# Second conditioning vector loaded as rows, and the stages beside it reordered, in a two-block network on one core

## The chip, the core and the metric

One NeuronCore of a Trainium2 chip runs the whole network in one launch. The metric is the device time of that launch in microseconds, of which three runs of the kernel before are shown, with their median.

## The reference, cut to what matters

Sequence length 512, width 1024, float32. Each of the two blocks has two layers. What the change touches:

```python
# conditioning: every norm is modulated by columns of a matrix-vector product
s_lat = silu(c);    sh, sc, gt = split(s_lat @ w_mod[i] + b_mod[i], 3)      # first block
c_act = silu(c_2);  mod = c_act @ w_ada[i] + b_ada[i]                       # second block
h = rms(x, g) * (1 + sc) + sh

# layer 1: convolution mixer
a, b, g = split(h @ cv_w_in); y = depthwise31(a * sigmoid(b)) + cv_db
x = x + gt * ((silu(layernorm(y)) * silu(g)) @ cv_w_out)

# layer 2: pool mixer
v, g = split(h @ pl_w_in); p = window_mean(v, w) - v        # w = 2, 4, 8, 16 by group
x = x + gt * (((p @ w_grp) * scale * silu(g)) @ pl_w_out)

# second block: fourier mixer, swiglu, retention (4 heads), swiglu, a last norm
```

## The kernel before, in words

Activations lie transposed: 8 chunks of 128 features (partitions) by 512 tokens. A product is a sum of output tiles of 128 by 512, one PSUM bank each, and four banks (`bank`, `SLOTS = 4`) are used in turn. Float32 accuracy comes from splitting both sides in a high and a low part in a fast format: `three` (lines 1518 to 1522) issues hi x hi, hi x lo and lo x hi, so one tile over 8 chunks is 24 matmuls.

Weights come in units of 128x1024. SyncE loads a unit to `w_raw` (4 slots), ScalarE writes its high part (`refill`, line 566), GpSimd writes `w_lo = w_raw - w_hi` (line 479), and TensorE may start the unit. A slot is filled again when TensorE has used it. ScalarE's `refill` stands in its program behind the work that empties the bank of the tile before, so a late bank is a late weight unit.

The conditioning vectors are matrix-vector products on VectorE: the silu of the vector stands in `c_all` (128x1024 in PSUM, each row the whole vector), and every block of 128 output columns is one multiply-and-reduce of a 128x1024 weight block with it (`sum_blocks`, line 1054, four blocks a group, `end_mods` at line 1062 copies the four sums). Groups are loaded to a ring of four places by SyncE (`mods`), whose order by hand with the weight loads is the order of the queue. `c_all` is built by `c_diagonal` (line 1067, eight diagonal blocks on VectorE) and `spread_c` (line 1637, eight float32 ones-products on TensorE), once for `c` at the start, and once for `c_2` behind the second four tiles of `pl_v`. Groups 4 to 11 belong to the first vector, 12 and later ones to the second.

The stages that the change touches:

- First norm (lines 1145 to 1155): per chunk VectorE does two sums (line 1114) and `first_lo` (line 1131). ScalarE writes the modulated chunk to `ps_stat` or `ps_bc` (line 677) and its high part (line 679). The products `x * rb` are GpSimd's (line 487).
- Convolution: VectorE does most taps; TensorE does some of the last two chunks', then the mean of the layer norm as ones-products (line 1704), then the last four tiles of `cv_g`.
- Layer norm: per chunk VectorE scales (line 1228), ScalarE applies the silu in place in `cv_acc` (line 746), VectorE multiplies by the gate (line 1233), ScalarE takes the high part (line 610) and VectorE the low part (line 1078).
- `out` on VectorE (line 1080) ends each mixer: per tile `x = x + gate * bank` (line 1100), the sum of squares for the next norm (line 996), and some groups of sums ahead of or between tiles; `prepare` (lines 976, 978) makes the next norm's factors before the tile `DC - 2`. TensorE's side of the norm is `stat` and `spread_by_halves` (lines 1583, 1607).
- `pl_grp`: VectorE multiplies the grouped product by scale and gate into `z_buf` (line 1285), ScalarE takes the high part into `h_hi`, VectorE the low part (line 1078). Four groups of sums (12 to 15) and `prepare(2)` stand ahead of it on VectorE.

## Time and profile before

| | us |
|---|---|
| median of 3 runs (lowest, highest) | 1668.54 (1668.02, 1669.42) |
| the profiled execution, its own time | 1666.55 |
| its span, first to last instruction | 1664.8 |
| TensorE busy in the span | 1630.5 (98%) |
| GpSimd, VectorE, ScalarE busy | 729.3, 823.1, 579.0 |
| granted TensorE clock, mean | 0.995 |

A busy TensorE in this profile is counted from modelled ends of matmuls, which overlap: a matmul is shown as 0.39 us long and the next one starts 0.23 us after it. The time between the starts is therefore the better measure of what a wait cost. All other numbers are as the profiler took them.

### The profile page before, as it was taken

How to read it: one execution, taken by the hardware profiler on the slowest of the kernel's cores; microseconds unless marked ns; L12 is line 12 of the kernel's file. 1: busy time of each engine (PE TensorE's matmuls, PEld its weight loads, DVE VectorE, ACT ScalarE, POOL GpSimd, SP SyncE). 2: the span in 40 equal slices, each digit the busy share in tenths (PEclk: the TensorE clock that was granted, in tenths of full speed). 3: DMA queues.
4: the chain of work that ended last, by engine and by line, in shares of the span. 5: the costliest groups of instructions: out<-in, count | busy, mean ns of one | idle time of the engine just before them, and what ended most of it. 6: DMA issues, size and time to landing. Idle time of an engine off the chain costs nothing.

```text
span 1664.8 us, 21014 instructions
## 1 busy us (share of the span) xinstructions
PE 1630.5 (98%) x7254; PEld 1323.2 (79%) x7254; DVE 823.1 (49%) x1265; ACT 579.0 (35%) x790; POOL 729.3 (44%) x344
## 2 busy tenths in 40 slices
PE   8999999999999999999999999999999999999998
PEld 6785778878778888888878888888888888888886
DVE  7899888887575343433365171451625311111114
ACT  5434434334434322222243332333333431222233
POOL 4899134443244444444444244333424344444442
PEclk9999999999999999999999999999999999999999
DMA  9351266384575555554442222222212222322221
GB/s 384 115 208 63 89 229 235 115 301 139 190 253 185 194 202 189 196 196 167 169 168 89 77 98 89 76 76 86 89 63 89 89 90 100 101 91 99 91 77 60
DMA packets 65442, 233.71 MB, mean 140 GB/s; under 512 B 7264, under 2 KB 7264, under 8 KB 65120
## 3 DMA queue, kind: packets, MB, share of 16 engines
q1 hardware_dynamic: 65376, 232.82, 39.9%
q8 instruction: 42, 0.69, 0.2%
q14 instruction: 24, 0.20, 0.0%
HBM read 230.69 MB, written 2.10 MB: 140 GB/s over the span
## 4 chain that ended last, share of the span: by engine, by line
issue 54%; POOL 24%; PE 9%; DVE 7%; ACT 1%; DMA 1%; DVEq 1%; POOLq 1%; ACTq 0%
POOL w_lo L479 23%; PE bank L1520 2%; PE bank L1521 2%; PE bank L1522 2%; DVE mods_ring L1054 1%; DMA mods_ring<-w_mods_in 1%; DVE ps_stat L1175 1%; DVE ps_bc L1175 1%; DVEq L1198 1%; PE bank L1551 1%; PE bank L1555 1%; PE bank L1552 1%; DVE z_buf L1233 1%; PE ps_stat L1583 0%; DVE x L1100 0%
## 5 line engine op out<-in xcount | busy, mean ns | idle before, releaser
L479 POOL TENSOR_TENSOR w_lo<-w_raw,w_hi 128x1024 fp32r<-128x1024 f32 x268 | 644.6, 2410 | 885.0 <-ACT w_hi L566 874.4
L1520 PE MATMUL bank<-h_hi,w_hi 128*128 128x512 f32 x1240 | 485.1, 391 | 1.4 <-DVE h_lo L1131 1.3
L1522 PE MATMUL bank<-h_hi,w_lo 128*128 128x512 f32 x1240 | 482.7, 389 | 0.0
L1521 PE MATMUL bank<-h_lo,w_hi 128*128 128x512 f32 x1240 | 482.6, 389 | 0.0
L566 ACT ACTIVATE w_hi<-w_raw 128x1024 fp32r<-128x1024 f32 x264 | 277.8, 1052 | 253.5 <-PE bank L1522 248.0
L1520 PEld LDWEIGHTS bank<-h_hi,w_hi 128*128 128x128 f32 x1240 | 232.8, 188 | 52.1 <-ACT h_hi L679 1.7
L1521 PEld LDWEIGHTS bank<-h_lo,w_hi 128*128 128x128 f32 x1240 | 232.8, 188 | 48.9 <-issue 1.0
L1522 PEld LDWEIGHTS bank<-h_hi,w_lo 128*128 128x128 f32 x1240 | 232.8, 188 | 48.7
L1520 PE MATMUL bank<-f_hi,w_hi 128*128 128x512 f32 x472 | 185.3, 393 | 7.2 <-POOL w_lo L479 6.0
L1521 PE MATMUL bank<-f_lo,w_hi 128*128 128x512 f32 x472 | 185.1, 392 | 0.0
L1522 PE MATMUL bank<-f_hi,w_lo 128*128 128x512 f32 x472 | 183.7, 389 | 0.0
L1352 DVE TENSOR_TENSOR z_buf<-bank,s_buf 128x512 f32<-128x512 f32 x44 | 30.4, 692 | 304.5 <-PE bank L1522 304.5
L1054 DVE CUSTOM_DVE_ANT_0 mods_ring<-mods_ring,c_all 128x1024 f32<-128x1024 f32 x144 | 168.2, 1216 | 7.9 <-DMA mods_ring<-w_mods_in 7.6
L610 ACT ACTIVATE f_hi<-z_buf 128x512 fp32r<-128x512 f32 (+1 forms) x96 | 60.1, 631 | 237.5 <-DVE z_buf L1352 190.9
L1100 DVE SCALAR_TENSOR_TENSOR x<-bank,mod,x 128x512 f32<-128x512 f32 x80 | 58.3, 730 | 157.3 <-PE bank L1522 155.3
L1078 DVE TENSOR_TENSOR f_lo<-z_buf,f_hi 128x512 fp32r<-128x512 f32 (+1 forms) x96 | 85.2, 887 | 69.9 <-ACT f_hi L610 68.7
L1520 PEld LDWEIGHTS bank<-f_hi,w_hi 128*128 128x128 f32 x472 | 88.7, 188 | 29.9 <-POOL w_lo L479 7.7
L1522 PEld LDWEIGHTS bank<-f_hi,w_lo 128*128 128x128 f32 x472 | 88.6, 188 | 19.6
L1521 PEld LDWEIGHTS bank<-f_lo,w_hi 128*128 128x128 f32 x472 | 88.6, 188 | 19.0 <-issue 0.2
L575 ACT ACTIVATE sq<-x 128x512 f32<-128x512 f32 x43 | 27.2, 632 | 136.1 <-DVE x L1100 136.1
L840 ACT ACTIVATE s_buf<-bank 128x512 f32<-128x512 f32 x44 | 26.3, 598 | 105.2 <-PE bank L1522 104.8
L1175 DVE SCALAR_TENSOR_TENSOR ps_bc<-cv_y,vec,ps_bc 128x512 f32<-128x512 f32 x84 | 62.9, 749 | 0.0
(264 smaller groups left out, 1864.5 us busy)
## 6 DMA issues: line engine op xcount, KB each, us to landing
mods_ring<-w_mods_in SPq DMA_DIRECT2D x152, 512.0 KB, 6.3
w_raw<-ff_in_in SPq DMA_DIRECT2D x88, 512.0 KB, 3.5
w_raw<-ret_in SPq DMA_DIRECT2D x64, 512.0 KB, 3.5
w_raw<-ff_out_in SPq DMA_DIRECT2D x32, 512.0 KB, 3.5
w_raw<-cv_ab_in SPq DMA_DIRECT2D x16, 512.0 KB, 6.0
w_raw<-ff_tail_in SPq DMA_DIRECT2D x16, 384.0 KB, 3.0
w_raw<-cv_g_in SPq DMA_DIRECT2D x8, 512.0 KB, 3.5
w_raw<-cv_out_in SPq DMA_DIRECT2D x8, 512.0 KB, 3.4
```

Of the source, the lines that this page charges most:

```text
L479: pool.tensor_tensor(w_lo[:, s, :], w_raw[:, s, :], w_hi[:, s, :].bitcast(F32), ALU.subtract).then_inc(lo_done, 1)
L566: act.activation(w_hi[:, u % SLOTS, :], w_raw[:, u % SLOTS, :], ACT.Copy).then_inc(hi_done, 1)
L575: act.activation(sq[:], src, ACT.Square).then_inc(sq_ready, 1)
L610: act.activation(dst, z_buf[:, q, :], ACT.Copy).then_inc(zh_ready, 1)
L1054: v.tensor_tensor_reduce(out=mods_ring[:, s, :], in0=mods_ring[:, s, :], in1=c_all[:], scale=1.0, scalar=0.0, op0=ALU.mult, op1=ALU.add, a ...
L1078: v.tensor_tensor(dst, z_buf[:, q, :], hi, ALU.subtract).then_inc(zl_ready, 1)
L1100: v.scalar_tensor_tensor(x[:, j, cols], bank[j % SLOTS][:, cols], gate(n, j), x[:, j, cols], ALU.mult, ALU.add).then_inc(left[j % SLOTS], 1)
L1175: v.scalar_tensor_tensor(acc[q][:] if out is None else out, y, weight, acc[q][:], ALU.mult, ALU.add).then_inc(tap_done, 1)
L1352: v.tensor_tensor(z_buf[:, q, :], bank[2 * q + 1][:], s_buf[:, q, :], ALU.mult).then_inc(left[2 * q + 1], 1)
L1520: pe.matmul(out, w_h, m_h, start=start, stop=False)
L1521: pe.matmul(out, w_h, m_l, start=False, stop=False)
L1522: return pe.matmul(out, w_l, m_h, start=False, stop=stop)
```

## The change

- The second vector comes from memory as 128 equal rows (`c_rows`, one DMA into `m_buf`, queued behind group 11). ScalarE writes its silu to `c_all` in two halves, ahead of the fifth pooled chunk's high part. The diagonals, the ones-products and the silu of `c_2` at the start go.
- First norm: from chunk 4 on, the modulated chunk goes to `m_buf` and GpSimd takes its low part.
- Mean of the layer norm: the first 3 chunks (9 matmuls) of the last tile of `cv_g` run ahead of its last two ones-products.
- Layer norm: the silu goes to `ps_stat`, one buffer, and waits for the product of the chunk before.
- Only the edges of `pl_v` are zeroed.
- `out` does its sums behind tiles, by a list of blocks per tile, and `prepare` before the last tile.
- `pl_grp`: the product is written to `ps_bc` and `ps_stat` in turn; three groups of sums stay ahead of it, and group 15 and `prepare(2)` go behind it.
- Group 22 is loaded and summed inside the first swiglu.

```diff
@@ SyncE
             mods(11)
+            sp.wait_ge(hl_ready, 2 * DC)
+            sp.wait_ge(hh_ready, 2 * DC)
+            sp.dma_start(c_rows, t["c_rows"]).then_inc(rows_in, 16)
             four(later("pl_g", 0), t["pl_g"], 0)
...
@@ GpSimd, first norm
+            for c in range(BY_POOL, DC):
+                pool.wait_ge(hh_ready, c + 1)
+                pool.wait_ge(hl_ready, c)
+                pool.tensor_tensor(h_lo[:, c, :], m_buf[:, c % 2, :], h_hi[:, c, :].bitcast(F32),
+                                   ALU.subtract).then_inc(hl_ready, 1)
...
@@ ScalarE
-            act.activation(c_2[:], vec[:, V_C + DC:V_C + 2 * DC], ACT.Silu)
...
-                m = (ps_stat, ps_bc)[c % 2]
+                m = (ps_stat[:], ps_bc[:])[c % 2] if c < BY_POOL else m_buf[:, c % 2, :]
...
-                    act.activation(cv_acc[:, c, :], cv_acc[:, c, :], ACT.Silu, bias=vec[:, V_LNB + c:V_LNB + c + 1],
+                    if c:
+                        act.wait_ge(z_ready, ZR0["cv"] + c)
+                    act.activation(ps_stat[:], cv_acc[:, c, :], ACT.Silu, bias=vec[:, V_LNB + c:V_LNB + c + 1],
...
             for j in range(DC):
+                if j == POOLED:
+                    act.wait_ge(rows_in, 16)
+                    act.wait_ge(msum_copied, 12 - G_START)
+                    for b in range(2):
+                        act.activation(c_all[:, b * T:(b + 1) * T], c_rows[:, b * T:(b + 1) * T],
+                                       ACT.Silu).then_inc(rows_done, 1)
                 act.wait_ge(z_ready, ZR0["pv"] + j + 1)
...
@@ VectorE
-                first_lo(c - 1)
-            first_lo(DC - 1)
+                if c <= BY_POOL:
+                    first_lo(c - 1)
...
+            v.memset(pl_v[:, :, 0:PAD], 0.0)
+            v.memset(pl_v[:, :, PAD + T:], 0.0).then_inc(win_step, 1)
             sum_mods(6)
-            v.memset(pl_v[:], 0.0).then_inc(win_step, 1)
-            out("cv_out", 0, "n1", g=7, upto=3, halves=True)
+            out("cv_out", 0, "n1", g=7, blocks=(2, 2, 2, 2, 2, 2))
...
-                if j == 2:
-                    c_diagonal(lambda k: c_2[:, k:k + 1])
...
-            v.wait_ge(c_all_done, 2)
-            for g in range(12, 16):
+            v.wait_ge(rows_done, 2)
+            for g in range(12, 15):
                 sum_mods(g)
-            prepare(2)
...
-                    v.scalar_tensor_tensor(z_buf[:, j % 2, :], bank[j % SLOTS][:], vec[:, V_POOL + j:V_POOL + j + 1],
+                    v.scalar_tensor_tensor(pool_z[j % 2][:], bank[j % SLOTS][:], vec[:, V_POOL + j:V_POOL + j + 1],
...
+            sum_mods(15)
+            prepare(2)
             sum_mods(16)
...
-            out("pl_out", 1, "n2", g=17, upto=2, halves=True, ahead=(f_hi, f_lo), shift=float(T))
+            out("pl_out", 1, "n2", g=17, blocks=(0, 4, 1, 3), ahead=(f_hi, f_lo), shift=float(T))
...
-            out("fr_out", 2, "n3", g=19, upto=4)
+            sum_mods(19)
+            out("fr_out", 2, "n3", g=20, blocks=(0, SLOTS, 0, SLOTS))
...
+                        sum_mods(g)
+                        out(f"out{layer}{p}", n, stat_of, g=g + 1, blocks=(0, SLOTS, 0, SLOTS if p == 0 else 0))
@@ VectorE, in out
-                    if stat is not None and ahead is None and j == DC - 2:
+                    if stat is not None and ahead is None and j == DC - 1:
                         prepare(int(stat[1]))
...
+                    for _ in range(blocks[j] if j < len(blocks) else 0):
+                        sum_blocks(g + done // SLOTS, (done % SLOTS,))
+                        done += 1
+                        if done % SLOTS == 0:
+                            end_mods(g + done // SLOTS - 1)
@@ TensorE
+                if c == 6:
+                    unit_ready("cv_g", 2 * SLOTS - 1)
+                    bank_ready("cv_g", 2 * SLOTS - 1)
+                    for k in range(EARLY_CHUNKS):
+                        tile(SLOTS - 1, k, h_hi, h_lo, DC)
...
-                    if (name, b) == ("pl_v", 1):
-                        pe.wait_ge(msum_copied, 12 - G_START)
-                        spread_c(1)
```

## Rows read from the trace of the kernel before

**Rows 1.** The page, part 1: busy us, share of the span, instructions of each engine.

```profile
PE 1630.5 (98%) x7254; PEld 1323.2 (79%) x7254; DVE 823.1 (49%) x1265; ACT 579.0 (35%) x790; POOL 729.3 (44%) x344
```

**Rows 2.** The waits of TensorE: us in total, times, longest us.

```profile
PE bank L1520 <- POOL w_lo L479: 6.0, 4, 3.1
PE bank L1551 <- DVE z_buf L1285: 2.9, 2, 2.1
...
PE bank L1704 <- DVE cv_acc L1210: 1.9, 1, 1.9
```

**Rows 3.** Busy us by stretch: PE, PEld, DVE, ACT, POOL; PEclk, DMA share, GB/s.

```profile
500.00:825.00 325.00, 325.00 (x1431) 268.21 (x1430) 128.93 (x205) 92.73 (x112) 142.02 (x59) 1.00 0.54 189
364.30:368.50 4.20, 4.19 (x12) 3.29 (x13) 3.93 (x5) 3.35 (x5) 2.63 (x1) 0.60 0.32 111
```

**Rows 4.** Timeline of TensorE, first norm: start, us, instruction, idle before it.

```profile
44.29 0.47 PE L1520 MATMUL bank<-h_hi,w_hi 128*128 128x512 f32 x1 [1.29 <-DVE h_lo L1131]
```

**Rows 5.** Timeline of VectorE, the end of the first norm.

```profile
43.45 0.69 DVE L1131 TENSOR_TENSOR h_lo<-ps_bc,h_hi 128x512 fp32r<-128x512 f32 x1 [1.53 <-ACT h_hi L679]
```

**Rows 6.** Groups of instructions by line and shape: count, busy us, mean ns, idle before.

```profile
L1078 DVE TENSOR_TENSOR h_lo<-z_buf,h_hi 128x512 fp32r<-128x512 f32 x8 | 11.5, 1450 | 0.0
...
L1233 DVE TENSOR_TENSOR z_buf<-cv_acc,cv_g 128x512 f32<-128x512 f32 x8 | 10.5, 1317 | 0.8 <-ACT cv_acc L746 0.7
...
L487 POOL TENSOR_TENSOR cv_g<-x,rb 128x512 f32<-128x512 f32 x6 | 8.4, 1436 | 0.0
```

**Rows 7.** Timeline of TensorE in cv_out: its two waits for w_lo.

```profile
210.44 0.50 PE L1551 MATMUL bank<-f_hi,w_hi 128*128 128x512 f32 x1 [0.95 <-POOL w_lo L479]
...
229.88 0.50 PE L1520 MATMUL bank<-f_hi,w_hi 128*128 128x512 f32 x1 [3.10 <-POOL w_lo L479]
```

**Rows 8.** Timeline of GpSimd in the layer norm.

```profile
208.00 2.38 POOL L479 TENSOR_TENSOR w_lo<-w_raw,w_hi 128x1024 fp32r<-128x1024 f32 x1 [4.63 <-ACT w_hi L566]
```

**Rows 9.** Timeline of ScalarE in the layer norm.

```profile
206.88 1.05 ACT L566 ACTIVATE w_hi<-w_raw 128x1024 fp32r<-128x1024 f32 x1
207.83 0.80 ACT L746 ACTIVATE cv_acc<-cv_acc,vec 128x512 f32<-128x512 f32 x1
```

**Rows 10.** Timeline of VectorE at the start of cv_out.

```profile
221.08 1.82 DVE L1241 MEMSET pl_v<- 128x2112 f32 x1 [0.38 <-issue]
...
225.05 0.75 DVE L1100 SCALAR_TENSOR_TENSOR x<-bank,mod,x 128x512 f32<-128x512 f32 x1
```

**Rows 11.** Timeline of TensorE around three norms: last matmul before, first after.

```profile
251.75 0.39 PE L1522 MATMUL bank<-f_hi,w_lo 128*128 128x512 f32 x1
...
259.53 0.48 PE L1551 MATMUL bank<-h_hi,w_hi 128*128 128x512 f32 x1
...
489.48 0.39 PE L1522 MATMUL bank<-f_hi,w_lo 128*128 128x512 f32 x1
...
496.13 0.50 PE L1551 MATMUL bank<-h_hi,w_hi 128*128 128x512 f32 x1 [0.24 <-ACT h_hi L602]
...
859.01 0.39 PE L1522 MATMUL bank<-f_hi,w_lo 128*128 128x512 f32 x1
...
864.42 0.50 PE L1551 MATMUL bank<-h_hi,w_hi 128*128 128x512 f32 x1 [0.24 <-ACT h_hi L602]
```

**Rows 12.** Timeline of TensorE in pl_v and at pl_grp's fifth tile.

```profile
302.99 0.39 PE L1522 MATMUL bank<-h_hi,w_lo 128*128 128x512 f32 x1
...
304.92 0.48 PE L1520 MATMUL bank<-h_hi,w_hi 128*128 128x512 f32 x1
...
354.92 0.47 PE L1520 MATMUL bank<-f_hi,w_hi 128*128 128x512 f32 x1 [0.71 <-issue]
```

**Rows 13.** Timeline of VectorE ahead of pl_grp's first product.

```profile
354.06 1.41 DVE L1285 SCALAR_TENSOR_TENSOR z_buf<-bank,vec,pl_g 128x512 f32<-128x512 f32 x2
```

**Rows 14.** Timeline of ScalarE, the fifth pooled chunk.

```profile
306.77 1.28 ACT L768 ACT_TABLE_LOAD   x1
```

**Rows 15.** DMA issues: count, KB each, median us to landing.

```profile
mods_ring<-w_mods_in SPq DMA_DIRECT2D x152, 512.0 KB, 6.3
```

More of the change, by code:

```diff
@@ L48 @@
 POOLED = 4
+EARLY_CHUNKS = 3
 MOD_COLS = 20 * DC
@@ L82 @@
 BY_VECTOR = 2
+BY_POOL = 4
 def due(j, first):
@@ L202, in build_program @@
         c_1 = sb("c_1", [P, DC])
-        c_2 = sb("c_2", [P, DC])
         mraw = sb("mraw", [P, MOD_COLS])
@@ L241, in build_program @@
         c_diag = m_buf[:].rearrange("p a n -> p (a n)")
+        c_rows = c_diag
         fr_raw = s_buf[:, 1, :].rearrange("p (k n) -> p k n", k=2)
@@ L263, in build_program @@
         v_mean = mtmp
+        pool_z = (ps_bc, ps_stat)
         head_sq = (sq[:], c_all[:, 0:T], c_all[:, T:2 * T], c_all[:, 0:T])
@@ L282, in build_program @@
         c_diag_ready, c_all_done = sem("c_diag_ready"), sem("c_all_done")
+        rows_in, rows_done = sem("rows_in"), sem("rows_done")
         first_sum, first_mod, x_sum = sem("first_sum"), sem("first_mod"), sem("x_sum")
@@ L404, in _ @@
             mods(21)
-            mods(22)
-            g = 23
+            g = 22
             def ffn(layer, g):
@@ L424, in ffn @@
                         g += 2
+                        if p == 0:
+                            mods(g)
+                            g += 1
                 return g
@@ L676, in first_h @@
                 act.wait_ge(hl_ready, max(c - 1, 1))
-                act.activation(m[:], cv_g[:, c, :], ACT.Identity, bias=bias, scale=aff[:, c:c + 1]).then_inc(m_ready, 1)
+                act.activation(m, cv_g[:, c, :], ACT.Identity, bias=bias, scale=aff[:, c:c + 1]).then_inc(m_ready, 1)
                 act.wait_ge(m_ready, c + 1)
-                act.activation(h_hi[:, c, :], m[:], ACT.Copy).then_inc(hh_ready, 1)
+                act.activation(h_hi[:, c, :], m, ACT.Copy).then_inc(hh_ready, 1)
             first_hi(0)
@@ L785, in _ @@
                 wait_left(act, "pl_grp", j)
-                hi(h_hi[:, j, :], j % 2)
+                act.activation(h_hi[:, j, :], pool_z[j % 2][:], ACT.Copy).then_inc(zh_ready, 1)
                 if j % 2:
@@ L1078, in lo, with out @@
                 v.tensor_tensor(dst, z_buf[:, q, :], hi, ALU.subtract).then_inc(zl_ready, 1)
-            def out(name, n, stat, per_unit=1, g=None, upto=2, ahead=None, first=0, shift=None, halves=False):
+            def out(name, n, stat, per_unit=1, g=None, blocks=(), ahead=None, first=0, shift=None):
+                done = 0
                 for j in range(DC):
-                    if g is not None and halves and j < 2 * upto:
-                        sum_blocks(g + j // 2, (2 * (j % 2), 2 * (j % 2) + 1))
-                        if j % 2:
-                            end_mods(g + j // 2)
-                    if g is not None and not halves and j < upto:
-                        sum_mods(g + j)
-                    if stat is not None and ahead is None and j == DC - 2:
+                    if stat is not None and ahead is None and j == DC - 1:
                         prepare(int(stat[1]))
@@ L1288, in _ @@
                     n = j - 1
-                    lo(h_lo[:, n, :], h_hi[:, n, :].bitcast(F32), Z0["pg"] + n, n % 2)
+                    v.wait_ge(zh_ready, Z0["pg"] + n + 1)
+                    v.tensor_tensor(h_lo[:, n, :], pool_z[n % 2][:], h_hi[:, n, :].bitcast(F32),
+                                    ALU.subtract).then_inc(zl_ready, 1)
+            sum_mods(15)
+            prepare(2)
             sum_mods(16)
@@ L1336, in _ @@
             v.wait_ge(mod_step, steps["mod"])
-            out("fr_out", 2, "n3", g=19, upto=4)
-            g = 23
+            sum_mods(19)
+            out("fr_out", 2, "n3", g=20, blocks=(0, SLOTS, 0, SLOTS))
+            g = 22
             norm(3, ST["n3"])
@@ L1359, in ffn @@
                         v.wait_ge(mod_step, steps["mod"])
-                    out(f"out{layer}{p}", n, stat if p == len(PARTS) - 1 else None, g=g)
-                    if g is not None:
-                        g += 2
+                    stat_of = stat if p == len(PARTS) - 1 else None
+                    if g is None:
+                        out(f"out{layer}{p}", n, stat_of)
+                    else:
+                        sum_mods(g)
+                        out(f"out{layer}{p}", n, stat_of, g=g + 1, blocks=(0, SLOTS, 0, SLOTS if p == 0 else 0))
+                        g += 3 if p == 0 else 2
             ffn(0, 3, "n4", g)
@@ L1718, in _ @@
                     pe.wait_ge(centered, DC)
-                for k in range(DC):
+                for k in range(EARLY_CHUNKS if s == SLOTS - 1 else 0, DC):
                     last = tile(s, k, h_hi, h_lo, DC)
@@ L2002, in layout @@
                               a["cv_ln_g"][0], a["cv_ln_b"][0], a["pl_scale"][0]]], axis=1)
+    out["c_rows"] = np.repeat(a["c_2"], P, axis=0)
     mods = [w for w in (*a["w_mod"], *a["w_ada_2"], a["w_ada_final_2"])]
```

2 lines of the change are left out of this document (1 added, 1 removed).

## The prediction, made before the change was run

> **What bounds the kernel now.** I read the page's first part before anything else: TensorE is busy 98% of the span [rows 1], so only time in which TensorE stands still, or work taken from it, can move the end. Next I asked the busy time of a long quiet stretch for TensorE's pace: 1431 matmuls in 325.00 us, 0.227 us each, at full granted clock [rows 3]. A matmul is shown as 0.39 us long [rows 11], so a wait shown as X us in brackets cost X + 0.16 us from start to start. With that rule I went through the list of TensorE's waits [rows 2] and placed each one in the timeline. They are few and short: four for `w_lo` (6.0 us), two for the pooled product of line 1285 (2.9), one for the last taps of the convolution (1.9), and some at the ends of norms. The forecast is a sum over these places; where VectorE, ScalarE or GpSimd get less work elsewhere it counts for nothing.
>
> **Where the numbers start.** The trace is of an execution of 1666.55 us with a span of 1664.8, so 1.75 us lie around the span. It is 1.99 us below the median of the runs shown, 1668.54. I subtract the sum from 1666.55 and add 1.99.
>
> **First norm.** TensorE waits 1.29 us at 44.29 for the last low part [rows 4], which VectorE does at 43.45 in 0.69 us, after ScalarE's high part [rows 5]. VectorE no longer does two low parts ahead of the last sums, so these come 1.3 us earlier. GpSimd does the last low part instead; the nearest row, its product of the same size, takes 1.44 us [rows 6], 0.75 more. Net 0.5 us. Ends: 0 (GpSimd starts late) and 1.3 (its price is no more than VectorE's). The spared 8-column silu at the start is followed by a wait for transfers: nothing.
>
> **Mean and layer norm.** The wait of 1.9 us at line 1704 [rows 2] gets 9 matmuls, 2.05 us, which then lack behind it. TensorE reaches `cv_out` 2.05 us earlier but then meets the next late thing: the fourth unit's `w_lo`, for which it already waits 0.95 (1.1 by the rule) at 210.44 [rows 7]. GpSimd makes it from 208.00 to 210.38 [rows 8], released by ScalarE's high part at 206.88 [rows 9]. So both together give only what ScalarE gains by 206.88. It stands there behind the silus and high parts of the first four chunks, and these behind VectorE's product of line 1233: 8 of them take 10.5 us, mean 1.32, where one takes 0.69 when nothing is in its way (0.69 is the row of the same size [rows 5]), so 5.0 us of waiting in it [rows 6]. With the silu in PSUM this product reads only one operand from SBUF. Against that, one PSUM buffer for the silu puts silu (0.80 [rows 9]) and product (0.69) of all chunks in one line: 8 x 1.5 = 12 us, plus two gate tiles with their high parts of 1.05 us, which is no more than the present stage. I take 1.0 us. Ends: 0, and 3.2 (2.05 + 1.1).
>
> In these rows a VectorE operation with two operands in SBUF lasts 1.32 and 1.45 us on average in two stages in which GpSimd works, twice the 0.69 [rows 6]. The Trainium skill, page SBUF — State Buffer, section "SBUF: two separate sides", states that such an operation and a GpSimd one exclude each other on a shared port pair for the whole instruction. By that rule the product of line 1233 is freed, which the trace's mean of 1.32 us supports, but the low part of line 1078, which keeps two SBUF operands in the layer norm, stays exposed; that speaks against the change and is the first rival below.
>
> **Start of cv_out.** TensorE's longest wait, 3.10 (3.26) at 229.88 [rows 7], is for the first unit of the second half. It hangs on VectorE's first `x` at 225.05 [rows 10]: from there 4.8 us of VectorE, square, high part and `w_lo` to the start of TensorE. Ahead of `x` the change takes away the memset (1.82 us; 64 of 2112 columns remain) and the two blocks between its end at 222.90 and 225.05, 2.15 us [rows 10]. `x` then comes at 221.1, or about 220 with something from the layer norm, and `w_lo` at 225 to 226. TensorE wants it at 229.88 - 3.26 - 1.5 (the two terms above) = 225.1. I take 3.2 us; ends 2.0 and 3.3. The 12 blocks now stand behind tiles 0 to 5, two each; they need 2 x 1.15 us of the 5.5 us (24 x 0.227) that a tile lasts.
>
> **Norms.** From the last matmul before to the first one after, norm 1 takes 7.78 us, norm 3 6.65, and norm 4, with the same code on TensorE, 5.41 [rows 11]. In the first two VectorE is behind with the tiles and `prepare`; in both the sums now end by tile 5 or earlier. Both should come to 5.4: 2.4 and 1.2 us. Lower ends 1.5 and 0.6, if `prepare` ahead of the last tile runs into the wait.
>
> **Ones-products of the second vector.** 302.99 to 304.92 is 1.93 us between matmuls that would follow at 0.23 [rows 12]: 1.7 us, on TensorE itself, so nothing hides it. The DMA that comes instead has 512 KB; such a load lands in 6.3 us [rows 15] and is issued behind group 11, well ahead of its use. On ScalarE the table load of 1.28 us [rows 14] only moves ahead of the fifth high part, with two silus of at most 0.80 [rows 9] behind it. VectorE waits for that, up to 2.9 us, but loses the eight diagonals in return.
>
> **Pool mixer.** TensorE waits 0.71 (0.87) at the fifth tile of `pl_grp` [rows 12], because VectorE's first product starts only at 354.06 [rows 13], behind four groups of sums. Then come the two waits of 2.9 together (3.2) at line 1551 [rows 2], and afterwards 12 matmuls take 4.20 us at a granted clock of 0.60, where 12 x 0.227 = 2.7: 1.5 us more [rows 3]. Together 5.6. With one group and `prepare` fewer ahead of it the first product starts with TensorE's first finished unit; with the product in PSUM the low parts, 1.45 us on average [rows 6], should take 0.69. What is late next is `w_lo` of the second unit of `pl_out`, by about 0.5 us. I take 5.1; ends 2.5 and 5.6. Group 15 and 16, now behind the products, must be done when the first tile of `pl_out` is, about 13.6 us after its start (60 x 0.227); 8 blocks and their loads take 10 to 12. That is the narrowest cover of the change; without it, 1 to 2 us come back, inside the lower end.
>
> **The other w_lo waits.** Of the 6.0 us in four waits 2.9 are left for three [rows 2], in `fr_out` and in the last part of the first swiglu: with 3 x 0.16 it is 3.4 us. In each the second tile's `x` waits for four blocks; it now comes ahead of them. I take 3.3; lower end 2.0.
>
> **Sum.** 0.5 + 1.0 + 3.2 + 2.4 + 1.2 + 1.7 + 5.1 + 3.3 = 18.4 us. The profiled execution would take 1648.15, its span 1646.4, and the median 1650.1 us. All lower ends: 0 + 0 + 2.0 + 1.5 + 0.6 + 1.7 + 2.5 + 2.0 = 10.3, so 1658.2. All upper: 1.3 + 3.2 + 3.3 + 2.4 + 1.2 + 1.7 + 5.6 + 3.4 = 22.1, so 1646.4.
>
> **Rivals.**
> 1. The exclusion moves on to the low parts of the layer norm. GpSimd's operation takes 2.38 us [rows 8]; three such in the stage can hold a low part up to 1.7 us (2.38 - 0.69) each, 5.1 us in all. Then the layer norm ends as late as now: nothing from it (-1.0) and 2.0 at the start of `cv_out` (-1.2). 1652.3 us. For: line 1078 shows the same long mean as line 1233 [rows 6]. Against: the product waited three times and is freed; a low part must happen to be due in the same moment.
> 2. The pool stage keeps its waits. The 2.9 us of table load and silus ahead of the fifth high part hold VectorE, the three groups wait for their loads behind it, and the first product is again late; or groups 15 and 16 hold the first `x` of `pl_out`. All 5.1 come back: 1655.2 us. For: the narrow cover named above. Against: a whole group and the eight diagonals have left.
> 3. Slower: the row load. ScalarE stops for it ahead of the fifth chunk, and every gate tile and every high part of a weight stand behind it, so each us becomes a us of TensorE once the loaded unit is used up. It decides from a landing about 18.4 us after ScalarE asks, just ahead of where the table load stands now [rows 14]; from 21.7 us on, the kernel is measurably slower, at 1671.9 or more. Against: even if issued only when asked, it would have to take three times the 6.3 us of its size [rows 15].
> 4. It doesn't do what it says: the waits are filled, but the same `w_lo` chain of ScalarE and GpSimd stops TensorE a tile later each time. Then 1.7 for the ones-products and little more stays: 1666 to 1669. Against: GpSimd is busy 729.3 of 1664.8 us [rows 1], so it has room.
>
> **How the numbers follow.** Forecast 0.62, with its own range 1647.0 to 1653.5; rival 1: 0.17; rival 2: 0.12; rival 4: 0.05; rival 3: 0.04. The range from 1646.0 to 1657.5 takes in the upper ends, rivals 1 and 2, and nearly all lower ends. What this kernel's measurement can tell from no change is about 0.2%, 3.3 us. Faster by more: 0.62 + 0.17 + 0.12 = 0.91; within: 0.05; slower: 0.04.
>
> **What would show it.** In the profile after: no wait at line 1704 but one for `w_lo` soon after `cv_out` begins; line 1233 at 0.69 us mean, and line 1078 there longer than that if rival 1 holds; no wait of 3 us in `cv_out`; norms 1 and 3 at 5.4 us; line 1637 only at the start; no wait at line 1551 for line 1285, and no stretch at a clock of 0.60 behind it; one `w_lo` wait of half a us instead of three. The prediction is wrong if TensorE shows a wait for ScalarE's silu of the rows, or if the waits for `w_lo` still sum to more than 3 us.

## The result, and the profile after

| | before | after |
|---|---|---|
| median of 6 runs each, us (lowest, highest) | 1669.28 (1668.02, 1671.21) | 1663.17 (1660.97, 1663.92) |
| profiled execution, its own time | 1666.55 | 1663.92 |
| its span | 1664.8 | 1662.1 |

The ratio is 0.9964, 95% interval 0.9952 to 0.9977: 6.1 us faster by the medians, where 18.4 were forecast. The time lies above the predicted range. One of the later executions of the kernel before took 3238.14 us, in the slow state, and stands in no ratio and in no range of times below.

The first reading is TensorE's busy time and its list of waits in the kernel after (us in total, times, longest), against [rows 1, 2].

```profile
PE 1634.3 (98%) x7238; PEld 1322.7 (80%) x7238; DVE 804.7 (48%) x1254; ACT 579.4 (35%) x791; POOL 733.9 (44%) x348
```

```profile
PE bank L1580 <- POOL w_lo L488: 5.4, 6, 1.7
PE ps_stat L1612 <- DVE ssum L1017: 4.0, 1, 4.0
...
PE bank L1549 <- POOL h_lo L500: 0.9, 1, 0.9
...
PE bank L1549 <- DVE x L1117: 0.6, 1, 0.6
```

The waits for line 1285's product, for the last taps and the 3.1 us wait are gone, as forecast. Those for `w_lo` are not: 6 of them, 5.4 us in all, where 8 took 8.7 before (6.0 at line 1520 and 2.7 at line 1551). TensorE shows 16 matmuls fewer and is yet busy 3.8 us longer, and one new wait of 4.0 us stands in norm 1. So the next step is a table of stretches between the same matmuls in both traces (starts in us):

| stretch, up to | before | after | after minus before |
|---|---|---|---|
| `cv_out` behind its first `w_lo` wait | 210.44 | 209.09 | -1.35 |
| last matmul of `cv_out` | 251.75 | 247.55 | -2.85 |
| first of `pl_v` (norm 1) | 259.53 | 260.93 | +5.60 |
| second shift product of the fourier mixer | 418.26 | 415.78 | -3.88 |
| first behind norm 3 | 496.13 | 490.89 | -2.76 |
| end of the unchanged part of the first swiglu | 828.16 | 824.11 | +1.19 |
| first behind norm 4 | 864.42 | 859.04 | -1.33 |
| first behind norm 5 (retention) | 1290.28 | 1286.07 | +1.17 |
| end of the span | 1664.8 | 1662.1 | +1.5 |

Two things stand out: norm 1 takes 5.6 us more, not 2.4 less, and the three stretches in which no line was changed take 3.9 us more together. In the page's view by stretch (PE, PEld, DVE, ACT, POOL; PEclk, DMA share, GB/s) the quiet stretch of [rows 3] holds 8 matmuls fewer at the same full clock, and the norm runs at 0.50, the lower of the two levels (1.2 GHz):

```profile
251.90:258.00 6.10, 6.03 (x22) 5.24 (x23) 1.23 (x6) 2.20 (x5) 4.67 (x2) 0.50 0.40 143
500.00:825.00 325.00, 324.57 (x1423) 266.39 (x1421) 131.93 (x213) 93.19 (x111) 144.55 (x60) 1.00 0.55 196
```

**Norm 1, backwards.** TensorE's timeline after, to be read against [rows 11]:

```profile
247.55 0.40 PE L1551 MATMUL bank<-f_hi,w_lo 128*128 128x512 f32 x1
251.97 1.86 PE L1612 MATMUL ps_stat<-ones,ssum 128*128 128x1 f32 x8 [4.02 <-DVE ssum L1017]
...
256.26 1.63 PE L1606 MATMUL ps_bc<-vec,ones 128*128 128x384 f32 x2
...
260.93 0.47 PE L1580 MATMUL bank<-h_hi,w_hi 128*128 128x512 f32 x1
```

4.42 us pass before the first sum column (1.47 before), and 8.96 from there to `pl_v` (6.31 before). A column is one of the small sums that `stat` makes of the norm's `ssum`. VectorE's sum is late since it waits for ScalarE's square of tile 5; ScalarE stands in front of that square in `refill`, for a load; and SyncE issued that load at 237.59, behind twelve blocks of sums. The timelines of VectorE, ScalarE and SyncE:

```profile
241.91 0.75 DVE L1117 SCALAR_TENSOR_TENSOR x<-bank,mod,x 128x512 f32<-128x512 f32 x1
245.60 0.70 DVE L1017 TENSOR_TENSOR ps_bc<-ps_bc,sq 128x512 f32<-128x512 f32 x1 [2.95 <-ACT sq L589]
```

```profile
243.99 1.06 ACT L580 ACTIVATE w_hi<-w_raw 128x1024 fp32r<-128x1024 f32 x1 [5.00 <-DMA w_raw<-pl_v_in]
244.96 0.61 ACT L589 ACTIVATE sq<-x 128x512 f32<-128x512 f32 x1
```

```profile
215.84 21.71 SPq L355 DMA_DIRECT2D mods_ring<-w_mods_in  x12
237.59 2.25 SPq L339 DMA_DIRECT2D w_raw<-pl_v_in  x4
```

A block's place in the ring is free only when VectorE has summed the block before it there. The tiles now come 5.7 us earlier on VectorE (tile 0 at 219.35, 225.05 in [rows 10]), but the sums of group 8, now behind tile 3, end at 237.11 where they ended at 238.43. The load of `pl_v` hangs on the sums, so it moved by 1.3 us (from 238.91) and the work that needs it by more than 5.

**Pool mixer.** The same pattern, from `pl_out`'s first unit, which stands in SyncE's queue behind groups 14 and 15. ScalarE, VectorE and TensorE:

```profile
356.28 1.06 ACT L580 ACTIVATE w_hi<-w_raw 128x1024 fp32r<-128x1024 f32 x1 [3.15 <-DMA w_raw<-pl_out_in]
357.24 0.58 ACT L807 ACTIVATE h_hi<-ps_bc 128x512 fp32r<-128x512 f32 x1
```

```profile
309.33 0.69 DVE L1099 TENSOR_TENSOR f_lo<-z_buf,f_hi 128x512 fp32r<-128x512 f32 x1 [1.91 <-ACT f_hi L624]
...
322.75 2.91 DVE L1285 TENSOR_TENSOR ps_bc<-pl_s 128x512 f32<-128x512 f32 x1
...
351.07 0.76 DVE L1305 SCALAR_TENSOR_TENSOR ps_bc<-bank,vec,pl_g 128x512 f32<-128x512 f32 x1 [2.86 <-PE bank L1551]
```

```profile
359.92 0.47 PE L1580 MATMUL bank<-h_hi,w_hi 128*128 128x512 f32 x1 [0.52 <-POOL w_lo L488]
...
362.20 0.50 PE L1580 MATMUL bank<-h_hi,w_hi 128*128 128x512 f32 x1 [1.58 <-POOL w_lo L488]
```

VectorE's first product waits 2.86 us for TensorE, so it is no longer late, as forecast. But two high parts stand behind the refill on ScalarE, and `w_lo` behind it on GpSimd. How long this takes differs between executions of the same kernel: in the second one (c4) ScalarE waits 1.55 us for that load and TensorE once, 0.77 us, where here it waits 0.52 and 1.58.

### The profile page after: what moved, and what is told of

The parts are those of the page before. It is cut to its first block, busy times and chain, and to the rows that moved or that the text cites. A ratio compares the mean times of both kernels' runs of the same rounds, so it can differ in the third digit from the quotient of the medians.

```text
span 1662.1 us, 20990 instructions
## 1 busy us (share of the span) xinstructions
PE 1634.3 (98%) x7238; PEld 1322.7 (80%) x7238; DVE 804.7 (48%) x1254; ACT 579.4 (35%) x791; POOL 733.9 (44%) x348
## 4 chain that ended last, share of the span: by engine, by line
issue 54%; POOL 26%; PE 9%; DVE 4%; DMA 2%; ACT 1%; POOLq 1%; SPq 0%; DVEq 0%; ACTq 0%
POOL w_lo L488 24%; PE bank L1549 3%; PE bank L1551 3%; PE bank L1550 3%; POOL cv_acc L536 2%; DVE mods_ring L1075 1%; DMA mods_ring<-w_mods_in 1%; DMA w_raw<-pl_out_in 0%; DVE x L1117 0%; DMA w_raw<-pl_v_in 0%; ACT sq L589 0%; DVE pl_s L1285 0%; PE bank L1580 0%; PE bank L1584 0%; PE ps_stat L1612 0%
```

## The experiments

All medians in us; each ratio is to runs of the kernel before taken with it, whose medians were 1668.4 to 1668.9. A difference between two variants is taken from their ratios; one from the kernel before is the difference of the medians. The intervals reach 1.5 to 2.5 us to each side, so differences of 1 or 2 us between variants rest on the traces. Where a base is named, the edit is to that kernel.

| run | base, edit | median | ratio (95%) |
|---|---|---|---|
| e1 | after, load of `pl_v` ahead | 1658.0 | 0.9932 (0.9918, 0.9947) |
| e2 | e1, load of `pl_out` ahead | 1655.35 | 0.9917 (0.9903, 0.9931) |
| e3 | after, TensorE's wait filled | 1660.42 | 0.9952 (0.9937, 0.9967) |
| e4 | before, rows alone | 1672.9 | 1.0026 (1.0014, 1.0037) |
| e5 | e2, block between | 1653.65 | 0.9914 (0.9901, 0.9928) |
| e6 | e4, silus behind the gate tile | 1670.74 | 1.0016 (1.0006, 1.0025) |
| e7 | e2, layer norm's silu in SBUF | 1659.09 | 0.9945 (0.9931, 0.9958) |
| e8 | e2, pool product in SBUF | 1661.13 | 0.9959 (0.9946, 0.9973) |
| e9 | e5, no early chunks | 1653.69 | 0.9917 (0.9901, 0.9932) |
| e10 | e5, silus behind the gate tile | 1653.51 | 0.9915 (0.9899, 0.9930) |
| e11 | before, load of `pl_v` ahead | 1667.41 | 0.9994 (0.9982, 1.0005) |
| e12 | e10, block between in `pl_out` | 1655.18 | 0.9919 (0.9904, 0.9934) |
| c1 | before again | 1668.86 | 0.9996 (0.9985, 1.0006) |
| c3 | e6, tile `c_2` and its silu kept | 1665.52 | 0.9984 (0.9973, 0.9995) |
| c4 | after again | 1662.00 | 0.9962 (0.9948, 0.9976) |
| p1 | after, 8 unused columns | 1656.83 | 0.9933 (0.9921, 0.9945) |
| p2 | e10, 24 unused columns | 1643.47 | 0.9852 (0.9837, 0.9867) |
| p3 | before, 8 unused columns | 1669.76 | 1.0004 (0.9995, 1.0014) |

### The late loads and the clock: e1, e2, e3, e11

```diff
@@ SyncE (e1, e11); `four` takes the units to load
+            four(later("pl_v", 0), t["pl_v"], 0, units=(0, 1))
             mods(9)
-            four(later("pl_v", 0), t["pl_v"], 0)
+            four("pl_v+0", t["pl_v"], 0, units=(2, 3))
@@ SyncE (e2)
-            mods(15)
             four(later("pl_out", 0), t["pl_out"], 0)
+            mods(15)
@@ TensorE, stat, n1 only (e3)
+                    bank_ready("pl_v", 0)
+                    keep_busy(6, bank[0])
                 pe.wait_ge(sum_step, SS0[name] + DC - 1)
```

> The kernel after, with the first two weight units of pl_v issued ahead of group 9 in SyncE's order (the other two behind it as now). Theory 1, the load is late: group 9's places come free only with VectorE's sums, pl_v's units stand behind them in SyncE's queue, ScalarE's high part of the first unit waits 5.0 us for its DMA at 243.99 with the square of tile 5 behind it, VectorE waits 2.95 us for that square, and TensorE 4.0 us for the last sum. Without it the DMA wait goes, the last sum comes some 2.6 us earlier, TensorE's wait falls to about 1.4 us, and the granted clock, now 0.50 from 251.9 to 258.0, stays near the 0.9 to 1.0 of before: 2.6 to 5.3 us less than the kernel after, 1657.9 to 1660.6 us. Theory 2, VectorE itself is late, with two blocks behind each of six tiles and the preparation ahead of the last: the wait for the last sum stays above 3 us and the time at 1663, within 1.

> As the run before it, and in the pool mixer too: the first four units of pl_out issued ahead of group 15. There ScalarE waits 3.15 us for the first of them (to 356.28) with two high parts of pl_grp behind it, and TensorE stands 1.7 us at 360.23 and 0.7 at 359.00. Theory 1: these go, another 1.7 to 2.4 us below the run before it. Theory 2 (GpSimd's low parts of the weights, or VectorE's products, set the pace of pl_grp and pl_out): the same time as the run before it, within 0.5.

> The kernel after, with six products of ones by 512 columns (about 0.68 us each, 4.1 in all) on TensorE ahead of its wait for norm 1's last sum, so that it doesn't stand still; the wait itself stays. Theory: of the 13.4 us from the last matmul of cv_out to the first of pl_v, 7.8 before, only 3.0 are the late sum; the other 2.6 are the norm's own small matmuls at a granted clock of 0.50 (8.96 us from the first sum column, 6.31 before), because TensorE had stood for 4 us. Filled, these 2.6 us come back: 1660.5 us. Rival: the norm's steps are late for another reason than the clock (ScalarE's high part of a weight ahead of its root, GpSimd), and the time stays at 1663, within 1.

> The kernel before, with only pl_v's first two units issued ahead of group 9, as in e1. Theory 1 says that this load became late because the change brought the rest forward, not the load: in the kernel before ScalarE waits only 0.61 us for it, with the square of tile 5 already done. Then no gain above 0.6 us: 1668 to 1669.3. Rival: the load was costing the kernel before as well, and 2 us or more are gained.

e1 took 5.3 us off the kernel after: theory 1. TensorE's wait fell from 4.0 to 0.9, though in the profiled execution the clock still fell behind it (the norm at 0.62 to 0.63). e2 took off another 2.5 by ratios whose intervals overlap. In its trace TensorE waits 0.35 and 0.20 us for `w_lo` at the start of `pl_out`, 1.57 in e1, and the stretch from `pl_v`'s first matmul to the second shift product takes 153.0 us in place of 154.1, so 1.1 of the 2.5 are seen. In the kernel before the same move is worth 1.0 us with an interval that includes nothing (e11): the load was made late by the change, which brought forward all but the load. e3 kept the wait and filled it, so that 12 products run at full clock:

```profile
247.89 5.31 PE L1606 MATMUL bank<-vec,ones 128*128 128x512 f32 x12
253.04 0.95 PE L1612 MATMUL ps_stat<-ones,ssum 128*128 128x1 f32 x8
...
258.17 0.50 PE L1580 MATMUL bank<-h_hi,w_hi 128*128 128x512 f32 x1 [0.24 <-ACT h_hi L616]
```

From first column to `pl_v` it takes 5.13 us in place of 8.96: 3.8 us of the norm were the low clock and not the wait. The filling lasts 5.3 us where 4.1 were expected, and ends about 1 us after the sum is ready, which costs part of that. The norm as a whole went from 13.38 to 10.52 us (12.66 in c4), and the time fell by 2.0 us by the ratios, 2.8 by the medians, with intervals that overlap.

### What is late next: e5, e9, e10, e12

```diff
@@ VectorE, out, behind the new x (e5: cv_out; e12: pl_out too)
+                    between = name == "cv_out" and j < len(blocks)
+                    if between:
+                        sum_blocks(g + done // SLOTS, (done % SLOTS,))
+                        done += 1
                     if stat is not None and j < (DC if ahead else DC - 1):
                         add_square(stat, j)
```

> The kernel with both loads moved ahead (e2), and in cv_out the first of each tile's two blocks put between VectorE's new x and the sum of its square, where VectorE stands 0.70 us for ScalarE's square. In e2 VectorE ends norm 1's last sum 1.3 us after TensorE's last matmul, and TensorE's granted clock falls in the norm. Theory: 0.70 us saved in each of six tiles, 4.2 us in all, is more than VectorE's delay, so the wait for the last sum (0.9 us) goes, the clock stays and the norm takes 5.4 us from last to first matmul instead of 9.3: 3 to 4 us less than e2's 1655.4, about 1652. Rival: what is late in norm 1 is no longer VectorE, and the time stays at 1655, within 1.

> The kernel with both loads ahead and a block between (e5, 1653.65), without the three early chunks of the last tile of cv_g: TensorE waits again for the last taps, 1.9 us. As forecast, the early chunks alone are worth little, since the fourth unit's w_lo stops TensorE at the start of cv_out anyway (now 1.7 us): then 1653.65 to 1654.2. Second theory: they also keep TensorE's clock, as the six columns behind the 1.9 us wait were seen at half pace (0.85 us apart instead of 0.63) in the profiles of e4 and e6 and not in that of the kernel before; then 1 to 1.6 us more, 1655.

> e5 (1653.65) with the silus of the rows behind the first gate tile, as in e6. Theory: VectorE no longer waits 1.9 us at the fifth pooled chunk nor, out of step, 2.90 us in its sum at 315.43. But in e5 TensorE doesn't wait for VectorE's products in pl_grp (they wait 2.4 us for TensorE), so this brings nothing there: 1653.65, within 0.6. Rival: groups 12 to 14 end sooner, with them the loads of 15 and 16, and pl_out's tiles, for which TensorE waits about 0.5 us near 398, come in time: 1653.

> e10 with the first of a tile's blocks between x and the square's sum in pl_out too. There TensorE stands about 0.5 us near 398 for the last x, VectorE being behind with 8 blocks of groups 17 and 18 and stood 0.70 us for ScalarE's square in each tile. Theory: the wait goes, 0.3 to 0.5 us less than e10. Rival: VectorE reaches pl_out's first x only behind group 16, whose blocks wait for their loads, and the saved time is spent there: the same.

In e5's profile norm 1 is clean: no wait, full clock, 5.42 us from 248.15 to 253.57, as forecast for the kernel after.

```profile
248.15 0.40 PE L1556 MATMUL bank<-f_hi,w_lo 128*128 128x512 f32 x1
248.39 0.95 PE L1617 MATMUL ps_stat<-ones,ssum 128*128 128x1 f32 x8
...
253.57 0.50 PE L1585 MATMUL bank<-h_hi,w_hi 128*128 128x512 f32 x1 [0.24 <-ACT h_hi L617]
```

The profiled execution of e5 spans 4.4 us less than that of e2, but the medians differ by 1.7 and the ratios by 0.5 us. e2's profiled execution (1658.80, others 1653.94 to 1655.38) was its slowest; most of e2's runs seem to lack the low clock in norm 1, whose 9.29 us against 5.42 are 3.9 of the 4.4. Dropping the early chunks (e9) changed nothing, as the forecast's pairing of that wait with the next one says, and no low clock showed behind the wait. e10 changed nothing either, since with three groups ahead of `pl_grp` VectorE waits there for TensorE anyway, and e12 gained nothing: the theory of a late last `x` is not borne out.

### The rows alone: e4, e6, c3

e4 is the kernel before with `c_rows`, its load, the silus on ScalarE, and without diagonals, ones-products, `c_2` and its silu. e6 moves the silus behind `pool_gate(0)`; c3 puts `c_2` and its silu back.

> The kernel before with the second vector loaded as rows and its silu written by ScalarE, and nothing else of the change. As forecast, 1.7 us less, which is the ones-products' time on TensorE: 1667.6 by the median 1669.3 of the kernel before, if ScalarE's table load and silus ahead of the fifth pooled chunk only take the room of the eight diagonals. Rival: VectorE stands for them (1.9 us at 309.33 in the kernel after), the three groups and the first product of pl_grp come later by 1 us or more, and the gain is 0.7 us or less.

> The rows alone (e4), with ScalarE's two silus of the rows behind the first gate tile of pl_g instead of ahead of the fifth pooled chunk's high part; the table load then comes with the gate tile, where the kernel before has it. Theory: e4 is slower than the kernel before (1672.9 against 1668.9) because VectorE waits 1.9 us instead of 0.7 for that high part and comes out of step with GpSimd's w_lo (its sum of two SBUF operands at 325.28 takes 2.90 us instead of 0.70), so that pl_grp's first product comes 4.5 us later than before and TensorE waits 3.1 us instead of 0.7. Then this kernel comes at 1667 to 1668, the 1.7 us of the ones-products below the kernel before. Rival: the row load in SyncE's queue or in memory traffic is what costs, and the time stays at 1671 to 1674.

> e6 (the rows alone, silus behind the gate tile) with the small silu of the second vector at the start left in. Theory: e6's 2.3 us above the kernel before are clock falls in the first 260 us, which chance or a small shift at the start brings; if the shift is the removed silu, this kernel comes to 1666.7 to 1667.5; if it is chance or the new load, it stays at 1670 to 1671. In either case the stretch from norm 1's end to the first product of the inverse transform is 1.5 us or so shorter than in the kernel before.

The forecast gave this edit 1.7 us; alone it costs 4. (In e4 and e6 `c_2` is gone too, and with it the place of `f_lo`, the subject of the next part.) In e4 VectorE's first product starts at 358.59 (354.06 in [rows 13]) and TensorE stands 3.08 us:

```profile
355.96 0.40 PE L1529 MATMUL bank<-f_hi,w_lo 128*128 128x512 f32 x1
359.44 0.52 PE L1527 MATMUL bank<-f_hi,w_hi 128*128 128x512 f32 x1 [3.08 <-issue]
```

With the silus behind the gate tile the stretch from `pl_v`'s first matmul to the second shift product is 157.1 us (e6) in place of 160.0 (e4) and 158.7 (before): the forecast's 1.7, but for 0.1. In c3 it is 156.1, against 158.3 in c1. Yet e6 was still slower than the kernel before by 2.3, and c3 faster by 3.2, more than the 1.3 to 2.1 that its first theory gave. By the ratios 5.3 us lie between these two, and what differs is 32 bytes per partition and one instruction of 0.2 us.

### The place of f_lo: p1, p2, p3

```diff
@@ buffers (p1, p3; 24 columns in p2)
         c_1 = sb("c_1", [P, DC])
+        sb("pad", [P, 8])
```

> The kernel after, with 8 unused columns of SBUF where the tile c_2 stood, and no other edit. The change takes the tile away, and all buffers allocated behind it, f_lo among them, move by 32 bytes in each partition: f_lo from byte 146240, a multiple of 64, to 146208, which is none. Theory: products that read f_lo and f_hi then run slower (between 740 and 754 us they start 233 ns apart, 229 in the kernel before; those of h_hi and h_lo stay at 227). Padded, they go back to 229, the stretch from 500 to 825 us holds 1431 matmuls again in place of 1423, and the time falls by 4 to 5.5 us, to 1657.5 to 1659. Rival: it is the removed ScalarE instruction that shifts something; then no change.

> e10 (1653.5) with 24 unused columns in that place: f_lo at byte 146304, a multiple of 128. Theory: 4 to 5 us less as above, 1649. If it is the multiple of 128 that counts, as h_hi, h_lo and f_hi stand on one and the kernel before's f_lo on none, the products of f_lo and f_hi come from 229 to 227 ns too: another 2 to 3 us, 1646.

> The kernel before, with 8 unused columns behind c_1 and no other edit: f_lo moves to byte 146272, no multiple of 64. Theory: it loses what the change lost by its place, 4 to 5.5 us: 1672.8 to 1674.3, with the products of f_lo and f_hi at 233 ns. Rival: no change, 1668.8 within 1.

Buffers stand one behind another in SBUF. With `c_2` gone, all buffers behind it start 32 bytes lower, `f_lo` among them. TensorE's timeline at two matmuls 24 apart, one tile, both on `f_hi` and `f_lo`, in the kernel after, p1 and p2:

```profile
741.15 0.40 PE L1549 MATMUL bank<-f_hi,w_hi 128*128 128x512 f32 x1
...
746.73 0.40 PE L1549 MATMUL bank<-f_hi,w_hi 128*128 128x512 f32 x1
```

```profile
740.96 0.39 PE L1550 MATMUL bank<-f_hi,w_hi 128*128 128x512 f32 x1
...
746.45 0.39 PE L1550 MATMUL bank<-f_hi,w_hi 128*128 128x512 f32 x1
```

```profile
724.66 0.39 PE L1555 MATMUL bank<-f_hi,w_hi 128*128 128x512 f32 x1
...
730.10 0.39 PE L1555 MATMUL bank<-f_hi,w_hi 128*128 128x512 f32 x1
```

| kernel | `f_lo` starts at byte | modulo 128 | one tile of 24 matmuls, us | each, ns |
|---|---|---|---|---|
| p2 | 146304 | 0 | 5.44 | 226.7 |
| before, p1 | 146240 | 64 | 5.49 to 5.50 | 229 |
| p3 | 146272 | 96 | 5.55 | 231 |
| after | 146208 | 32 | 5.58 | 232.5 |

Tiles on `h_hi` and `h_lo`, which don't move, take 5.44 in all of them. p1 is 5.0 us below the kernel after (by the mean of the ratios of after and c4), with nothing changed but the place. From the first matmul behind norm 3 to the end of the span it takes 1166.97 us, the kernel after 1171.25 and c4 1171.18, so 4.3 of the 5.0 are seen there; the 1416 matmuls of lines 1549 to 1551 on `f_hi` and `f_lo`, three groups of 472 on the page, give 5.0 at the 3.5 ns each between 229 and 232.5. p3 lost 1.1 us by the medians, with an interval that takes in nothing (0.9995 to 1.0014), and not the 4 to 5.5 expected: its place is not the one that the change gave, and better by a third to a half; some 2 ns each would be 2.8 us. Its stretch from 500 to 825 us, in which TensorE now stands 0.5 us, holds 1427 matmuls and not the 1431 expected. p2, the version that beats both kernels, takes 25.2 us off the kernel before (1643.47 against 1668.66). 10.5 of them are e10 against p2 by the ratios, 9.4 by the two spans. 5.8 ns each would give 8.2. The traces show 0.7 more: the 96 matmuls on the retention's `v_hi` and `v_lo`, which lie behind `f_lo`, start 234 ns apart in e10 and 227 in p2.

The Trainium skill, page SBUF — State Buffer, section "Operand start alignment", says that an operand must start at a multiple of its element's size. All these kernels keep to that; the times above are what the runs show of a start that is legal and not a multiple of 128 bytes. It was tried for `f_lo` and what stands behind it, and no other buffer was moved alone, so which of them counts is open, and so is why it does.

### Two undone parts: e7, e8

> e2 with the layer norm's silu written in place in cv_acc (SBUF) again, without its wait for the product. As forecast, the PSUM silu is worth 1.0 us of TensorE at the start of cv_out, as VectorE's products take 0.69 us in place of 1.32: 1656.4. Rival: VectorE's end of the layer norm is what matters, since its first x, its square sums and norm 1 hang on it; then up to 5 us of waiting in the products comes back there and norm 1's wait grows: 1658 or more. Third: the one PSUM buffer's chain costs as much as it gives, and the time stays at 1655.4, within 1.

> e2 with pl_grp's products written to z_buf (SBUF) again. As forecast, the low parts then take 1.45 us on average in place of 0.69 and TensorE's waits for the products in pl_out come back, with the low clock behind them: 2.5 to 4.4 us more than e2, 1658 to 1660. Rival: as the first product comes 3 us earlier in e2 than in the kernel before, the low parts have room and only w_lo is late: 1655.4, within 1.

By the ratios both parts are worth more than the forecast gave them: 4.7 us for the layer norm's silu in PSUM, 7.0 for the pool product. VectorE's groups by shape (count, busy us, mean ns) in e7, e2 and e8:

```profile
L1254 DVE TENSOR_TENSOR z_buf<-cv_acc,cv_g 128x512 f32<-128x512 f32 x8 | 10.6, 1320 | 0.8 <-ACT cv_acc L760 0.7
L1098 DVE TENSOR_TENSOR f_lo<-z_buf,f_hi 128x512 fp32r<-128x512 f32 x8 | 5.5, 682 | 0.1
```

```profile
L1100 DVE TENSOR_TENSOR f_lo<-z_buf,f_hi 128x512 fp32r<-128x512 f32 x8 | 7.5, 935 | 0.1
L1256 DVE TENSOR_TENSOR z_buf<-ps_stat,cv_g 128x512 f32<-128x512 f32 x8 | 5.5, 686 | 2.2 <-ACT ps_stat L762 2.2
```

```profile
L1311 DVE TENSOR_TENSOR h_lo<-z_buf,h_hi 128x512 fp32r<-128x512 f32 x8 | 10.0, 1251 | 0.1
```

The layer norm's product falls from 1320 to 686 ns in PSUM, and its low part, which keeps two SBUF operands, rises from 682 to 935: of 5.1 us that VectorE gains, 2.0 are lost again. The Trainium skill, page SBUF — State Buffer, section "SBUF: two separate sides", states that a VectorE operation with two SBUF operands and a GpSimd one that reads SBUF exclude each other for the whole instruction. By that rule this is what should be seen, and the trace agrees: the exclusion moved in part. From the first matmul of `cv_out` to the one behind its `w_lo` wait takes 9.15 us in e7 (200.85 to 210.00) and 8.05 in e2 (201.78 to 209.83): 1.1 us, which is what the forecast gave this part. Norm 1 takes another 0.7 (9.97 against 9.29), as the wait for its sum is 1.7 in place of 0.9 us. The other 2.9 of the 4.7 do not show between these two profiled executions (1659.12 and 1658.80), as e2's had the low clock in norm 1, which most of its other runs seem to lack; that e7's longer wait brings it every time is likely and not shown. In e8 TensorE stands 2.01 us for `w_lo` at 356.19 and 2.57 at 364.48, and the clock is low behind the second wait (0.71 from 363.0 to 368.9). From `pl_v`'s first matmul to the second shift product it takes 158.3 us, e2 153.0.

### Second executions: c1, c4

> The kernel before, unchanged, for a second profiled execution. Its runs scatter from 1664 to 1673 us. Theory: the scatter is TensorE's granted clock behind short waits, which fell in some executions and not in others with the same wait (at 175 to 178 us 0.64 in e6, 1.00 in the kernel before, 1.9 us of waiting ahead of both). Then this profile shows the same waits as the first, within 0.3 us each, and if its time is 2 us or more above 1666.55 it shows a stretch of low clock at 176, at 230, at norm 1 or in norm 3 that the first has not. Rival: the waits themselves differ from run to run.

> The kernel after, unchanged, for a second profiled execution. Theory: its 4.0 us wait for the last sum of norm 1 is always long enough, and the clock falls behind it every time: the norm takes 13.0 to 13.5 us from last to first matmul again, 0.50 granted, and its runs scatter less than those of the kernel before. The time is 1663, within 1.5.

c1 has the waits of [rows 2] within 0.3 us, but for three: the two for norm sums (2.1) are one of 1.0, the 0.7 in `pl_grp` is 0.2, and one of 1.2 near 21 us is 1.9. And it has a low clock where [rows 7]'s execution has none, behind the same wait. By stretch, first in c1 and then in the kernel before:

```profile
230.00:235.00 5.00, 4.70 (x14) 3.72 (x15) 4.30 (x8) 1.58 (x2) 2.63 (x2) 0.66 0.73 215
```

```profile
230.00:235.00 5.00, 5.00 (x22) 4.12 (x23) 4.14 (x7) 1.70 (x3) 2.41 (x1) 1.00 0.68 222
```

Matmuls there start 0.43 us apart in place of 0.23. That made TensorE late enough that VectorE's sum was in time: norm 1 took 5.41 us (253.75 to 259.16) in c1 and 7.78 in [rows 11]. The two costs stand in for each other: in c3 and p3, too, the clock is low at 231 (0.50) and norm 1 takes 5.41 and 5.42, in e4 and e6 it is full at 232 and norm 1 takes 9.3 and 8.5.

In norm 3 c1 shows the same wait as [rows 11]'s execution (1.02 us) with the low clock behind it, 0.57 from 489.7 to 497.7, where that execution kept 1.00:

```profile
489.70:497.70 8.00, 7.99 (x37) 7.21 (x37) 1.88 (x5) 3.16 (x7) 4.66 (x2) 0.57 0.97 383
```

Norm 3 took 9.37 us there and 6.65 in [rows 11]; it took 8.9 to 9.4 in e4, e11 and p3, and 6.6 to 6.7 in c3 and e6. So what the change gains in norm 3 is 1.2 us against one execution of the kernel before and 3.9 against the other.

c4 had the fall again: 4.23 us to the first column, 12.66 from last to first matmul (13.0 to 13.5 expected), 0.53 from 251.6 to 257.5. Behind 4 us it came in both executions. Between `pl_v`'s first matmul and the second shift product c4 took 153.35 us, against 154.85 in the first execution, and c1 158.25.

## Why the prediction was wrong, by its steps

- **"The spared 8-column silu at the start ... nothing."** This step failed, and it is the one that no row of the trace of before could have priced: with the silu went its tile, and with the tile the place of `f_lo`. 5.0 us, on the path, most of it in stages that the forecast called unchanged (3.9 in the first table). It also breaks the assumption that the pace of [rows 3] carries over.
- **"Norms. Both should come to 5.4: 2.4 and 1.2 us."** For norm 1 this failed by 8 us: 13.38 in place of 5.4. I followed the blocks on VectorE, and followed neither their places in the ring to SyncE's queue nor the load behind them to ScalarE's `refill`. e1 shows 5.3 us of it; e3 shows that 3.8 of the 13.38 were the low clock. Norm 1's 2.4 were also partly no gain to be had: in c1 that norm took 5.41 already. Norm 3 came to the 5.4 forecast. Its 1.2 holds against [rows 11]; against c1 it is 3.9.
- **Pool mixer, 5.1 (2.5 to 5.6).** The stretch gained 3.88 with the 1.7 of the ones-products, so 2.2: just below the lower end. Between the second executions (c1, c4) it is 4.9, so 3.2, inside the range. The first product came in time and the z_buf waits went, as forecast. What is missing is the wait for the late load, which the forecast priced at 0.5 us of `w_lo` and which took 2.1 in one execution and 0.8 in the other. Rival 2 named the stage, but with table load and the cover of groups 15 and 16 as causes; the cause was the load.
- **Ones-products, 1.7.** TensorE's part came. On ScalarE the silus do not only "move": in the kernel after VectorE waits 1.91 us for the fifth high part, then 2.91 in one sum that takes 0.70 elsewhere. With three groups ahead of the first product this is covered; with four it costs more than the 1.7 (e4's stretch is 2.9 us longer than e6's).
- **First norm 0.5, mean and layer norm 1.0, start of cv_out 3.2.** Measured 0.3 (44.29 to 43.99), 1.05 and 2.85. The reasoning that the early chunks only meet the next `w_lo` wait held (e9), and so did the 1.0 for the PSUM silu (1.1 in e7); that the same silu also shortens norm 1 is not in the forecast.
- **The other w_lo waits and norm 3, 3.3 + 1.2.** 2.76 to norm 3 and 1.33 to norm 4, 4.1 of 4.5.
- **Rivals and signs.** 1 was seen in VectorE's rows, at 2.0 us in place of 5.1 and without its price on TensorE. Its reason "for" was read from the wrong stage: the 1.45 us of line 1078 in [rows 6] are the pool mixer's `h_lo`, and the layer norm's low parts took 0.68 before. 3 did not come. Of 4 a part came, a longer `w_lo` wait at the start of `cv_out` (1.71 for 0.95) and one at the start of `pl_out`. The sign against the prediction, more than 3 us of waits for `w_lo`, was there: 5.4, and 4.1 in c4. None held a late weight load or a moved buffer. The sign was right: faster by 0.36%.

The misses add up. Between the two profiled executions the time fell by 2.6 us (1666.55 to 1663.92), 15.8 short of the forecast: 3.9 in the unchanged stretches, 8.0 in norm 1, 2.9 in the pool mixer and 0.9 in small terms are 15.7. Between the medians only 12.3 are missing, as the profiled execution of the kernel before was 2.7 us below its median; c1 and [rows 7] show what such a difference is made of.

## What to carry to other kernels

Where sums free the places of a ring, moving them behind tiles also moves each load that stands behind the ring's in the same queue: follow it through the queue to the in-order engine that waits for it, and to what stands behind that wait. A buffer that is taken away moves all buffers behind it; compare the time between matmuls in unchanged stages before reading anything else. Of four places of `f_lo` and what stands behind it, the multiple of 128 bytes was the fastest; it is worth trying for other operands, which these runs did not. Two executions of one kernel differed by 1.5 to 2.7 us in a single norm or stage, so a gain of that size wants more than one trace on each side. A TensorE wait can cost more than its length by what the clock makes of the serial steps behind it (8.96 us against 5.13), so it can pay to fill it where it can't be removed (e3).

## What the runs showed of the hardware that was not expected

- A float32r matmul of 512 columns started every 226.7, 229, 231 or 232.5 ns, with `f_lo` and the buffers behind it at 0, 64, 96 or 32 bytes past a multiple of 128.
- The same TensorE wait was followed by full clock in one execution and by the lower level in another: 3.1 us at 230 (1.00 before, 0.66 in c1), and 1.9 us ahead of 175 (1.00 before, 0.64 in e6). In norm 1 it fell behind 0.93 us in e1 and e2 and not behind 1.1 us in e8 (1.00 from 249.0 to 254.6). Behind 1.0 us in norm 3 it was 1.00 in the kernel before and 0.57 in c1. This fits the scatter of the kernel before over 1664 to 1673 us (mean clock 0.994 or 0.995 in its eight shortest later runs, 0.990 to 0.992 in the six longest), though no run shows that it is all of it; after, whose profiles both show the fall in norm 1, took 1660.9 to 1663.9.
- What stays open: why the place of a buffer changes the time between matmuls, and what decides the clock's fall behind waits of 1 to 3 us.
